# From the last projected tile to the first expert of a one-core hybrid decoder step: the order of the copies, the last two exponentials, the logit shifts and the router's parts

## The chip, the cores and the metric

One core of one Trainium2 chip runs the whole step as one program. The metric is the device time of one execution in microseconds (us); lower is better. Times inside the profile count from the first instruction of the profiled execution.

## What is computed

One layer of a decoder over 1024 prompt tokens (with 16 learned tokens ahead of them) and 8 x 8 sample tokens: a mixer (forgetting attention, a state-space group, causal pooling), an output projection, a layer norm, a router and a mixture of 16 experts of which each token takes two, and a second layer norm. The change lies between the output projection and the first expert, which the reference writes so (cut):

```python
def post_norm_block(x, mix, w_out, ln1_g, ln1_b, w_router, b_router, w_gate, w_up, w_down, ln2_g, ln2_b):
    h = layer_norm(ALPHA * x + mix @ w_out, ln1_g, ln1_b)
    f = moe(h.reshape(-1, D_MODEL), w_router, b_router, w_gate, w_up, w_down).reshape(h.shape)
    return layer_norm(ALPHA * h + f, ln2_g, ln2_b)

def moe(h, w_router, b_router, w_gate, w_up, w_down):
    aff = jax.nn.sigmoid(h.astype(f32) @ w_router.astype(f32))
    biased = aff + b_router.astype(f32)
    ...  # the best of four groups of experts, and the best two of its four experts
    w_sel = w_sel / w_sel.sum(-1, keepdims=True)
    ...
    hid = jax.nn.silu(a) * b * gates[..., None].astype(h.dtype)
    return jnp.einsum('nef,efd->nd', hid, w_down)
```

## The kernel before

Every engine has its own instruction list, written by hand, and runs it strictly in that order; the lists meet only at semaphores (`wait_ge`, `then_inc`). The tokens are cut into NT = 9 tiles: tiles 0 to 7 hold 128 tokens of the prompt, tile 8 (NT - 1) the 64 sample tokens. All matmuls are in float32.

For each tile t TensorE projects it in four quarters (`project`, L2254; L2249 for tile 8), DVE adds the residual (`residual`, L2917; `residual_samples`, L2923) and takes mean and variance (`measure`, L2929 to L2932). TensorE turns the tile on its side (`turn`, L2266) and ScalarE copies it out (`x_turned`, L2664). ScalarE takes the square root of the variance (`deviation`, L2650), DVE forms scale and shift (`scale_shift`, L2937 and L2938), ScalarE centres the tile (`centre`, L2656), DVE multiplies it by the gain (`gained`, L2943), and POOL adds the norm's shift (L2862). The router's logits are made from the turned tile before the norm: TensorE makes four parts (`route_parts`, L2286), ScalarE copies them (`take_parts`, L2671), TensorE adds them (`route`, L2292), DVE applies the norm's scale and shift to the 16 logits of a token (`shift_logits`: L2948 first, with both inputs in SBUF, then L2951, which reads the sum from PSUM), and ScalarE takes the exponential (`take_logits`, L2675) of which DVE makes the sigmoid in `choose`. TensorE works one tile ahead: while it projects tile t, the other engines finish tile t - 1.

ScalarE's functions come in tables. Exp and Sqrt lie in different ones, and the program loads a table (ACT_TABLE_LOAD) wherever the next function in the list is not in the one loaded; two dummy activations on one column (L2742, L2747) set where that happens around the last tile.

Experts are filled in four batches of tiles, the last of which is tiles 7 and 8. For it `choose(3)` (from L3011 on DVE) picks two experts per token, `ranks(3)` counts on TensorE (L2302 to L2307), `slots(3)` turns ranks into rows of a buffer in HBM (DVE, ending at L3072), and POOL scatters the tokens there (`scatter`, L2855, four issues). The first two experts' main rows come from tiles 0 to 6 alone (loaded by SP, L2131), so TensorE turns them (`turn_rows`, L2419) and starts on expert 0's gate and up (`gate_or_up`, L2428) before the last batch is chosen. After expert 0 and 1's down projections (L2458) it takes up the rows left over, which SP reloads (L2141) once the last scatter has landed, and then expert 2 and the rest, with weights that SP streams in. For tile 8 DVE does the norm's end by itself in two operations, L3156 (subtract the mean, times gain, both inputs in SBUF) and L3161.

The order around the change, before. TensorE: `project(8)` with `turn(7)` and `route_parts(7)` between its quarters, `route(7)`, `turn_rows(0)`, `turn(8)`, the first half of expert 0's gate, `route_parts(8)`, a quarter of the gate, `route(8)`, the last quarter, `turn_rows(1)`, expert 0's up, `ranks(3)`. ScalarE: ..., `take_parts(7)`, `take_logits(7)`, dummy Sqrt, `copy_rows(0)` (L2717; the gate waits for it through `s_xc`), `x_turned(8)`, `deviation(8)`, dummy Exp, `take_parts(8)`, `take_logits(8)`, `copy_rows(1)`. DVE: `measure(7)`, `scale_shift(7)`, `residual_samples`, `measure(8)`, `gained(7)`, `shift_logits(7)`, `scale_shift(8)`, L3156, `shift_logits(8)`, `choose(3)`, L3161, `slots(3)`.

Of the kernel before, what the change touches and what calls it, by code (L numbers as in the profile page):

```python
# [23 lines left out]
ACT = mybir.ActivationFunctionType  # L24
# [71 lines left out]
def hybrid_step(nc, A, O):  # L96

    ctx = ExitStack()
    with ctx:
# [1707 lines left out]
        with phase() as (mem, block):  # L1807
# [425 lines left out]
            def _(pe):  # L2233
# [189 lines left out]
                def gate_or_up(e, which, js=(0, 1), ks=range(KD)):  # L2423
                    w = (gate_w, up_w)[which](e)
                    n = MAIN if e < FIRST else CAP
                    for j in js:
                        for k in ks:
                            last = T.matmul(bank[gu_bank(e) + which][:, CAP * j:CAP * j + n],  # L2428
                                            w[:, k * DE + j * P:k * DE + (j + 1) * P],
                                            xall[:, e % 5, k, 0:n], start=(k == 0), stop=(k == KD - 1))  # L2430
                    return last
# [99 lines left out]
                pe.wait_ge(s_gw[0], 16)  # L2531
                pe.wait_ge(s_xc, 2)
                pe.wait_ge(s_res, NT)
                gate_or_up(0, 0, js=(0,))
                route_parts(t)
                gate_or_up(0, 0, js=(1,), ks=range(0, 4))
                route(t)
                gate_or_up(0, 0, js=(1,), ks=range(4, KD)).then_inc(s_gt, 1)
                pe.wait_ge(s_xe[1], 16)
                turn_rows(1, xe[1])  # L2540
                pe.wait_ge(s_uw[0], 16)
# [102 lines left out]
            def _(act):  # L2644
# [22 lines left out]
                def take_parts(t):  # L2667
                    act.wait_ge(s_pa, t + 1)
                    if t >= 2:
                        act.wait_ge(s_lg, t - 1)  # L2670
                    S.copy(part[t % 2], bank[B_LG][:, 0:P]).then_inc(s_pk, 1)  # L2671
# [13 lines left out]
                for t in range(NT):  # L2685
                    d, dec = t // 2, t < BS
                    if dec and t % 2 == 0:
                        keys(d, 0)
                    if t >= 1:
                        x_turned(t - 1)  # L2690
                    if dec and t % 2:
                        act.wait_ge(s_mx, d + 1)
                        if d >= 1:
                            act.wait_ge(s_tt, d)
                        S.activation(pr_, bank[B_SC][:, 0:NK], ACT.Exp, bias=st[:, 0:1],
                                     accum_out=st[:, 1:2]).then_inc(s_ex, 1)
                    if t >= 1:
                        deviation(t - 1)
                        centre(t - 1)
                        take_parts(t - 1)  # L2700
                    if dec and t % 2 == 0:
                        keys(d, 1)
                    elif dec:
                        if t == NT - 2:
                            take_logits(t - 1)
                        act.wait_ge(s_pv, d + 1)
                        act.wait_ge(s_rc, d + 1)
                        if d >= 1:
                            act.wait_ge(s_ot, d)
                        S.activation(wo_s, bank[B_OUT][:, :], ACT.Copy, scale=st[:, 2:3]).then_inc(s_wo, 1)  # L2710
                    if t >= 1 and t != NT - 2:
                        take_logits(t - 1)

                def copy_rows(e):
# [24 lines left out]
                                 bank[gu_bank(e)][:, 0:2 * CAP].rearrange("p (j n) -> p j n", j=2)[:, :, 0:n],  # L2739
                                 ACT.Silu).then_inc(s_si, 1)  # L2740

                S.activation(ln[2][:, 18:19], ident[:, 0:1], ACT.Sqrt).then_inc(s_tl, 1)  # L2742
                act.wait_ge(s_mm, NT)
                copy_rows(0)
                x_turned(NT - 1)
                deviation(NT - 1)
                S.activation(ln[2][:, 19:20], ident[:, 0:1], ACT.Exp).then_inc(s_tl, 1)  # L2747
                take_parts(NT - 1)
                take_logits(NT - 1)
                copy_rows(1)  # L2750
# [159 lines left out]
            def _(dve):  # L2910
# [209 lines left out]
                for t in range(1, NT):  # L3120
                    d, dec = t // 2, t < BS
                    if dec and t % 2:
                        maxima(d)
                    measure(t - 1)
                    scale_shift(t - 1)
                    if t == NT - 1:
                        residual_samples()
                        measure(t)
                    gained(t - 1)
                    if dec and t % 2:  # L3130
                        turned(d)
                    elif dec:
                        new_keys(d)
                    if t == 5:
                        choose(0)
                        weights(0)
                    if t == 6:
                        slots(0)
                    if t == 7:
                        slots(1)  # L3140
                    shift_logits(t - 1)
                    if t == 6:
                        choose(1)
                        weights(1)
                    if t == 7:
                        choose(2)
                    if dec and t % 2:
                        outputs(d)
                    if t == 7:
                        slots(2)  # L3150
                    if t < NT - 1:
                        residual(t)
                scale_shift(NT - 1)
                hs = h_all[0:NSA, NT - 1, :]
                dve.wait_ge(s_ht, 2 * NT)
                V.scalar_tensor_tensor(hs, hs, ln[(NT - 1) % 3][0:NSA, 12:13], gb[0:NSA, 0, :],  # L3156
# [155 lines left out]
```

## Time and profile before

| | |
|---|---|
| device time, three runs | 967.07, 967.51, 971.95 us (median 967.51) |
| span of the profiled execution | 970.1 us (the profile states no other time for it) |
| TensorE (PE) busy | 899.2 us, 93% of the span |
| DVE, ScalarE (ACT), POOL busy | 435.0, 319.1, 214.3 us (45%, 33%, 22%) |
| mean granted TensorE clock | 0.983 of full speed |
| chain that ended last, by engine | PE 39%, DVE 4%, DMA 3%, issue 1% |
| costliest part of that chain, by line | gate and up (L2428) 12%, output projection (L2254) 12%, down (L2458) 5% |

The shares are means over the whole span, over stages that have different limits. What an edit at one place is worth has to be read there: at which moment each engine starts, and what it waited for.

### The profile page before, as it was taken

The page shows a single profiled execution, that of the slowest core. Times are in us where ns is not written, and L with a number is a line of the kernel's source. Part 1 is how long each engine was busy: PE and PEld are TensorE (multiplying, and loading weights), DVE is VectorE, ACT ScalarE, POOL GpSimd, SP SyncE. Part 2 cuts the span into 40 slices and gives each one's busy share as a digit, 9 for nine tenths or more (in the row PEclk, how much of TensorE's full clock was granted, in tenths as well). Part 3 has the DMA queues.
Part 4 walks back from the last instruction along what each step waited for, and adds up shares of the span by engine and source line. Part 5 has one row for each costly group of instructions (what it writes and reads, how often), then busy time and mean ns, then how long its engine had stood idle before and what let it go on. Part 6 is the DMA issues. An engine that isn't in the chain of part 4 may idle for free. (4 is left out here: it accounts for less than half of the span.)

```text
span 970.1 us, 13981 instructions
## 1 busy us (share of the span) xinstructions
PE 899.2 (93%) x5135; PEld 571.8 (59%) x5135; DVE 435.0 (45%) x1303; ACT 319.1 (33%) x652; POOL 214.3 (22%) x297
## 2 busy tenths in 40 slices
PE   5899999999999999999889999997989999999975
PEld 5655645555566565555564545444877887877521
DVE  5589889812344444344643242775700100001157
ACT  6750514622333333234522333324122121121312
POOL 3069200001102145781120000152100000000065
PEclk9999999999999999999999999999999999999988
DMA  9460000363993015421941211158799888967295
GB/s 234 120 229 1 1 1 1 99 218 72 412 426 124 35 45 151 156 109 50 344 155 33 77 45 44 46 200 338 278 318 352 316 307 273 390 224 278 88 345 208
DMA packets 63679, 173.25 MB, mean 179 GB/s; under 512 B 17416, under 2 KB 26687, under 8 KB 58103
## 3 DMA queue, kind: packets, MB, share of 16 engines
q1 hardware_dynamic: 55143, 141.64, 41.8%
q0 software_dynamic: 8368, 30.41, 8.7%
q8 instruction: 43, 0.70, 0.3%
q14 instruction: 29, 0.24, 0.1%
q10 hardware_dynamic: 96, 0.26, 0.1%
HBM read 113.24 MB, written 59.11 MB: 178 GB/s over the span
## 5 line engine op out<-in xcount | busy, mean ns | idle before, releaser
L1496 PE MATMUL banks<-xT,arena 128*128 128x384 f32 (+1 forms) x384 | 123.9, 478 | 6.0 <-DVE mx L1707 4.1
L2254 PE MATMUL banks<-arena,mixT 128*128 128x512 f32 x256 | 116.5, 600 | 0.0
L1496 PEld LDWEIGHTS banks<-xT,arena 128*128 128x128 f32 x384 | 71.6, 190 | 56.9 <-DVE mx L1707 10.8
L1615 ACT ACTIVATE arena<-arena,mx 128x128 f32<-128x128 f32 (+8 forms) x72 | 58.6, 813 | 77.8 <-DVE mx L1707 77.2
L2428 PEld LDWEIGHTS banks<-mixT,arena 128*128 128x128 f32 x576 | 77.6, 190 | 6.8 <-issue 6.7
L2428 PE MATMUL banks<-mixT,arena 128*128 128x160 f32 (+1 forms) x576 | 79.5, 298 | 0.8 <-issue 0.8
L2254 PEld LDWEIGHTS banks<-arena,mixT 128*128 128x128 f32 x256 | 46.8, 192 | 49.1 <-issue 49.1
L2428 PE MATMUL banks<-mixT,v_tok 128*128 128x160 f32 (+1 forms) x448 | 62.9, 302 | 5.0 <-issue 5.0
L2428 PEld LDWEIGHTS banks<-mixT,v_tok 128*128 128x128 f32 x448 | 61.9, 195 | 8.4 <-issue 8.4
L2894 POOL DMA_INDIRECT arena<-y_park,slot_s x17 | 16.1, 948 | 228.7 <-DMA y_park<-arena 223.8
L535 PE MATMUL banks<-mixT,xT 128*128 128x512 f32 x144 | 62.7, 594 | 0.0
L2458 PE MATMUL banks<-arena,mixT 128*128 128x512 f32 x128 | 57.3, 593 | 0.0
L1378 POOL TENSOR_TENSOR diag<-arena,causal 128x128 f32<-128x128 f32 (+1 forms) x72 | 29.9, 432 | 123.5 <-DVE mx L1707 118.3
L462 POOL COPY arena<-arena 32x96 f32<-32x96 f32 (+1 forms) x96 | 45.3, 472 | 49.4 <-DMA x_park<-arena 45.4
L1527 PE MATMUL banks<-ident,arena 128*128 128x128 f32 (+1 forms) x360 | 47.8, 266 | 7.9 <-ACT arena L1615 2.9
L494 PE MATMUL banks<-xT,v_tok 128*128 128x384 f32 (+1 forms) x160 | 50.8, 473 | 1.2 <-issue 1.2
L3169 DVE TENSOR_TENSOR mixT<-mixT,banks 128x320 f32<-128x320 f32 (+1 forms) x16 | 7.7, 478 | 98.2 <-PE banks L2428 98.2
L3192 DVE COPY arena<-banks 128x512 f32<-128x512 f32 x20 | 13.8, 692 | 84.4 <-PE banks L2458 59.8
L1527 PEld LDWEIGHTS banks<-ident,arena 128*128 128x128 f32 (+1 forms) x360 | 36.5, 139 | 24.9 <-issue 9.9
L1516 PE MATMUL banks<-arena 64*128 64x512 f32 (+5 forms) x240 | 49.3, 512 | 1.6 <-DVE mx L1707 1.6
L1707 DVE CUSTOM_DVE_ANT_0 arena<-banks,arena 128x512 f32<-128x512 f32 (+4 forms) x64 | 36.1, 586 | 29.2 <-PE banks L1516 29.0
L1542 PE MATMUL banks<-arena,v_tok 128*64 128x128 f32 (+1 forms) x720 | 47.6, 268 | 0.0
(436 smaller groups left out, 1349.0 us busy)
## 6 DMA issues: line engine op xcount, KB each, us to landing
arena<-in_w_down SPq DMA_DIRECT2D x16, 1024.0 KB, 8.4
arena<-in_w_gate SPq DMA_DIRECT2D x9, 1024.0 KB, 6.3
arena<-in_w_up SPq DMA_DIRECT2D x9, 1024.0 KB, 9.4
x_slots<-xT SPq DMA_DIRECT2D x4, 2048.0 KB, 14.0
y_park<-xT SPq DMA_DIRECT2D x4, 2048.0 KB, 30.2
y_park<-arena SPq DMA_DIRECT2D x16, 512.0 KB, 4.6
v_tok<-in_w_gate SPq DMA_DIRECT2D x7, 1024.0 KB, 6.0
v_tok<-in_w_up SPq DMA_DIRECT2D x7, 1024.0 KB, 6.6
```

Source lines behind the costliest of these rows:

```text
L462: last = G.tensor_copy(U4[32 * j:32 * j + 32, 4 * m + q, c0:c1], uT[32 * q:32 * q + 32, m, L * c0:L * c1].rearrange("p (c j) -> p c j", j= ...
L494: last = T.matmul(bank[2 + n % 2][:, 0:cn], w[:, k, m * P:(m + 1) * P], xT[:, k, c0:c0 + cn], start=(k == 0), stop=(k == KD - 1))
L535: last = T.matmul(bank[t % 2][:, :], xT[:, k, t * P:(t + 1) * P], w_v[:, k, :], start=(k == 0), stop=(k == KD - 1))
L1496: last = T.matmul(b[:, 0:cn], w[:, k, :], xT[:, k, c0:c0 + cn], start=(k == 0), stop=(k == KD - 1))
L1516: T.matmul(b[0:nq(t), 0:w], qT[i % 2][r, t * P:t * P + nq(t)], kT[i % 2][r, c0:c0 + w], start=True, stop=True).then_inc(s_ring, 1)
L1527: last = T.transpose(b[0:w, j * q:(j + 1) * q], sc[(NT * i + t) % 2][h][0:q, kb * P:kb * P + w], ident[0:q, 0:q])
L1542: last = T.matmul(bank[6 + n % 2][HD * h:HD * h + HD, at:at + q], v_tok[0:w, kb, i * P + h * HD:i * P + h * HD + HD], pt[u % 2][h][0:w, j ...
L1615: S.activation(row, row, ACT.Exp, bias=mx[0:q, 2 * t + h, len(parts(t)) - 1:len(parts(t))], scale=-1.0, accum_out=lsum[0:q, 2 * t + h:2 * ...
L1707: ins = V.tensor_tensor_reduce(sc[(NT * i + t) % 2][h][0:q, k0:k0 + kn], b[0:q, k0 - c0:k0 - c0 + kn], row, -1.0, 3.0e38 if first else mx[ ...
L2254: last = T.matmul(bank[half], mixT[:, k, META + t * P:META + (t + 1) * P], w_oh[half][:, k, :], start=(k == 0), stop=(k == KD - 1))
L2428: last = T.matmul(bank[gu_bank(e) + which][:, CAP * j:CAP * j + n], w[:, k * DE + j * P:k * DE + (j + 1) * P], xall[:, e % 5, k, 0:n], sta ...
L2458: last = T.matmul(bank[out_bank(out_no(e)) + half], hid[e % 6][:, j, 0:MAIN], w_dn[e % 5][:, j * D + 512 * half:j * D + 512 * half + 512], ...
```

## The change

The diff has three places. On TensorE the first part of expert 0's gate ahead of `route_parts(8)` is halved (four of eight blocks of the first column half), the other four go between `route_parts(8)` and `route(8)`, and the whole second column half goes behind `route(8)`. On ScalarE `take_logits(7)` leaves the loop and stands behind the dummy Exp, and the dummy Sqrt is dropped. On DVE, in the last turn of the loop, `shift_logits(7)` and `scale_shift(8)` stand ahead of `gained(7)` instead of behind it.

```diff
--- before.py
+++ after.py
@@ -2531,11 +2531,11 @@
                 pe.wait_ge(s_gw[0], 16)
                 pe.wait_ge(s_xc, 2)
                 pe.wait_ge(s_res, NT)
-                gate_or_up(0, 0, js=(0,))
+                gate_or_up(0, 0, js=(0,), ks=range(0, 4))
                 route_parts(t)
-                gate_or_up(0, 0, js=(1,), ks=range(0, 4))
+                gate_or_up(0, 0, js=(0,), ks=range(4, KD))
                 route(t)
-                gate_or_up(0, 0, js=(1,), ks=range(4, KD)).then_inc(s_gt, 1)
+                gate_or_up(0, 0, js=(1,)).then_inc(s_gt, 1)
                 pe.wait_ge(s_xe[1], 16)
                 turn_rows(1, xe[1])
                 pe.wait_ge(s_uw[0], 16)
@@ -2708,7 +2708,7 @@
                         if d >= 1:
                             act.wait_ge(s_ot, d)
                         S.activation(wo_s, bank[B_OUT][:, :], ACT.Copy, scale=st[:, 2:3]).then_inc(s_wo, 1)
-                    if t >= 1 and t != NT - 2:
+                    if t >= 1 and t < NT - 2:
                         take_logits(t - 1)
 
                 def copy_rows(e):
@@ -2739,12 +2739,12 @@
                                  bank[gu_bank(e)][:, 0:2 * CAP].rearrange("p (j n) -> p j n", j=2)[:, :, 0:n],
                                  ACT.Silu).then_inc(s_si, 1)
 
-                S.activation(ln[2][:, 18:19], ident[:, 0:1], ACT.Sqrt).then_inc(s_tl, 1)
                 act.wait_ge(s_mm, NT)
                 copy_rows(0)
                 x_turned(NT - 1)
                 deviation(NT - 1)
                 S.activation(ln[2][:, 19:20], ident[:, 0:1], ACT.Exp).then_inc(s_tl, 1)
+                take_logits(NT - 2)
                 take_parts(NT - 1)
                 take_logits(NT - 1)
                 copy_rows(1)
@@ -3126,6 +3126,8 @@
                     if t == NT - 1:
                         residual_samples()
                         measure(t)
+                        shift_logits(t - 1)
+                        scale_shift(t)
                     gained(t - 1)
                     if dec and t % 2:
                         turned(d)
@@ -3138,7 +3140,8 @@
                         slots(0)
                     if t == 7:
                         slots(1)
-                    shift_logits(t - 1)
+                    if t < NT - 1:
+                        shift_logits(t - 1)
                     if t == 6:
                         choose(1)
                         weights(1)
@@ -3150,7 +3153,6 @@
                         slots(2)
                     if t < NT - 1:
                         residual(t)
-                scale_shift(NT - 1)
                 hs = h_all[0:NSA, NT - 1, :]
                 dve.wait_ge(s_ht, 2 * NT)
                 V.scalar_tensor_tensor(hs, hs, ln[(NT - 1) % 3][0:NSA, 12:13], gb[0:NSA, 0, :],
```

## Rows read from the trace of the kernel before

**Rows 1.** Timeline of TensorE: start, duration (us), engine, line, operation, [idle before, releaser].

```profile
671.08 1.09 PE L2266 MATMUL banks<-ident,xT 128*128 128x128 f32 x8
677.15 3.75 PE L2428 MATMUL banks<-mixT,v_tok 128*128 128x128 f32 x16 [4.97 <-issue]
680.83 1.03 PE L2286 MATMUL banks<-arena,w_rg 128*32 128x128 f32 x16
...
689.19 0.37 PE L2302 MATMUL banks<-arena,v_tok 128*128 128x16 f32 x2 [0.67 <-DVE arena L3037]
...
705.18 1.17 PE L2419 MATMUL banks<-ident,arena 128*128 128x128 f32 x8 [0.64 <-DMA arena<-x_slots]
707.58 1.17 PE L2419 MATMUL banks<-ident,gb 128*128 128x128 f32 x8 [1.24 <-DMA gb<-x_slots]
```

**Rows 2.** Timeline of ScalarE, from take_logits(7) to the copies of expert 0's rows.

```profile
674.36 0.21 ACT L2675 ACTIVATE el<-shift_l 128x16 f32<-128x16 f32 x1 [3.66 <-DVE shift_l L2951]
674.59 1.28 ACT L2742 ACT_TABLE_LOAD   x1
...
675.99 1.05 ACT L2717 COPY mixT<-banks 128x512 f32<-128x512 f32 x2
```

**Rows 3.** Windows: stretch, length, busy us (instructions) by engine, PEclk, DMA share, GB/s.

```profile
497.40:500.80 3.40, 3.18 (x10) 2.44 (x11) 0.00 (x0) 1.17 (x2) 3.22 (x6) 0.50 0.61 148
...
674.85:681.68 6.83, 4.53 (x32) 4.09 (x32) 1.71 (x4) 4.75 (x9) 1.48 (x1) 0.50 1.00 413
688.00:691.00 3.00, 2.33 (x19) 2.11 (x18) 2.63 (x10) 0.00 (x0) 0.00 (x0) 1.00 0.88 352
```

**Rows 4.** Timeline of DVE, from the last tile's variance to its shifted logits.

```profile
672.69 1.22 DVE L2943 TENSOR_TENSOR xT<-xT,gb 128x1024 f32<-128x1024 f32 x1
673.82 0.23 DVE L2948 SCALAR_TENSOR_TENSOR shift_l<-gsum,ln_st 128x16 f32<-128x16 f32 x1
674.09 0.23 DVE L2951 SCALAR_TENSOR_TENSOR shift_l<-banks,ln_st,shift_l 128x16 f32<-128x16 f32 x1
678.15 0.16 DVE L2937 RECIPROCAL ln_st<-ln_st 128x1 f32<-128x1 f32 x1 [3.83 <-ACT ln_st L2650]
...
678.48 1.26 DVE L3156 SCALAR_TENSOR_TENSOR xT<-xT,ln_st,gb 64x1024 f32<-64x1024 f32 x1
679.68 0.22 DVE L2948 SCALAR_TENSOR_TENSOR shift_l<-gsum,ln_st 128x16 f32<-128x16 f32 x1
683.19 0.23 DVE L2951 SCALAR_TENSOR_TENSOR shift_l<-banks,ln_st,shift_l 128x16 f32<-128x16 f32 x1 [3.29 <-PE banks L2292]
```

**Rows 5.** Landings: gate 0 (657.4), up (667.0, 668.3), scatters (655 on; 693 on).

```profile
DMA to landing us min/median/max: 5.4/5.4/5.4
...
DMA to landing us min/median/max: 6.2/8.6/11.1
...
DMA to landing us min/median/max: 4.3/4.8/5.3
...
DMA to landing us min/median/max: 3.4/3.7/3.8
```

**Rows 6.** Timeline of POOL and DVE, on the first tile (525) and on tile 7 (674).

```profile
525.69 2.35 POOL L2862 TENSOR_TENSOR xT<-xT,gb 128x1024 f32<-128x1024 f32 x1 [21.01 <-DVE xT L2943]
...
525.96 2.11 DVE L2948 SCALAR_TENSOR_TENSOR shift_l<-gsum,ln_st 128x16 f32<-128x16 f32 x1
...
673.99 2.33 POOL L2862 TENSOR_TENSOR xT<-xT,gb 128x1024 f32<-128x1024 f32 x1 [12.05 <-DVE xT L2943]
```

**Rows 7.** One POOL copy, twelve later (ns min/median/max, first and last start), a DVE row.

```profile
L462 POOL COPY arena<-arena x1: 697/697/697, 94.2 to 94.2; 32x84 f32<-32x84 f32 x1
...
L462 POOL COPY arena<-arena x12: 319/329/2877, 95.7 to 101.2; 32x84 f32<-32x84 f32 x12
...
94.62 0.81 DVE L859 TENSOR_TENSOR mixT<-arena,en 128x512 f32<-128x512 f32 x1
```

**Rows 8.** Timeline of TensorE, ahead of the stretch from 497.40 in rows 3.

```profile
497.62 0.66 PE L2324 MATMUL banks<-ident,arena 128*128 128x128 f32 x2 [2.53 <-PEq L117]
```

## The prediction

> **What bounds the kernel now.** I read the page first (TensorE busy 93% of the span, its granted clock at 9 tenths or more nearly everywhere), then the chain of work that ended last around the change, and then each engine's instructions in order of time from 664 to 710 us. The stretch has one large hole. TensorE ends the turn of the last tile (L2266) at 672.17 and starts the first expert's gate (L2428) 4.97 us later, at 677.15 [rows 1]. The profile puts no releaser there, so I looked at what the gate waits for: the expert rows copied by ScalarE. ScalarE sits at take_logits(7) until 674.36, loads the table of Sqrt (1.28 us from 674.59), and only then copies the rows, from 675.99 [rows 2]. The clock then costs a second time: from 674.85 to 681.68 it was granted at 0.50, the 1.2 GHz level; TensorE was busy 4.53 us of that, and half of it, 2.27 us, is what the full level would have saved [rows 3].
>
> What follows is a chain through DVE: the last logits (L2951, 683.19), choose(3), the ranks on TensorE (L2302, 689.19, after 0.67 us idle), slots(3), the scatter by POOL, and the reload of rows for which TensorE waits 0.64 us at 705.18 and 1.24 us at 707.58 [rows 1, 4]. TensorE's own work between ranks and reload is nearly as long as that chain: if TensorE alone is late it has 0.64 + 1.24 = 1.88 us to spare. From 705 on everything is ordered by these events, so a shift of the logits shifts the rest.
>
> **The change, part by part.**
>
> ScalarE. The wait of take_logits(7), its Exp table load and the dummy Sqrt with its load leave the front of the queue. The Sqrt table stays loaded from deviation(7). copy_rows(0) now follows the transposes, which end before 671.08 [rows 1]; two copies take 1.05 together [rows 2], so by my estimate the second ends at 671.6. x_turned(8) follows the turn of tile 8 (ends 672.17) by another half of that: 672.75. deviation(8) needs the variance, which DVE ends at about 672.75 (the next operation there starts at 672.69 [rows 4]); I allow it 0.25 (take_logits, of sixteen columns, took 0.21 [rows 2]): 673.05. Behind it stand the one Exp load of 1.28 and the dummy [rows 2], then take_logits(7) and take_parts(8), at about 674.85. Moving take_logits(7) there costs nothing: choose(3) needs its result only later, and its 0.21 us lie in front of a take_parts that still has 0.8 us to spare (below).
>
> TensorE. The gate can start at 672.1: its weights landed 5.4 us after 657.4, and the up weights of experts 0 and 1 land 6.2 and 11.1 us after 667.0 and 668.3 [rows 5], where they will be wanted at 678 and 687. At the half clock 16 of these matmuls took 3.75 us [rows 1], so eight at full clock take 0.94. The gate runs eight to 673.0, waits until 673.25 for the shifted logits of tile 7 (below), then come route_parts(8) at half of its 1.03 us [rows 1], eight more to 674.75, and route(8) at 674.9, when the part copy is there. Its logits are in the bank at about 675.3. Splitting the gate in another place adds no instruction.
>
> DVE. shift_logits(7) goes ahead of gained(7): 672.69 + 0.27 + 0.23 = 673.2 [rows 4]. scale_shift(8) follows at 673.1 to 673.2; 0.33 us later, by the distance of L2937 and L3156, comes gained(7): start 673.45, 1.13 to the next start (672.69 to 673.82), so L3156 starts at 674.6 and ends, after 1.26, at 675.85. shift_logits(8) follows at 675.8, and its second half, L2951, 0.27 later: 676.05 against 683.19 before [rows 4]. That alone is a gain of 7.1 us, and DVE, not route(8) at 675.3, sets it.
>
> POOL. This is the part that I charge to the change. gained(7) releases POOL's addition of the shift (L2862, 2.33 us). Before, it ran from 673.99 while DVE waited for the deviation [rows 4, 6]; that idle time was its cover. Now gained(7) ends at 674.7 and L3156 and L2948 stand right behind it. On an earlier tile L2862 ran at 525.69 and L2948, whose inputs both lie in SBUF, took 2.11 us instead of 0.22 and ended 0.03 after POOL [rows 4, 6]; L2951, with one input in PSUM, took its normal 0.23 beside the L2862 at 673.99. So the two engines exclude each other. L3156 starts 0.15 us ahead of POOL and runs; POOL waits. Who is next at 675.85? In the first stage a POOL copy begun at 94.2 took 0.697 us where the median of twelve a little later is 0.329; it ended at 94.9, inside a DVE operation that had started at 94.62 and ran 0.81 [rows 7]. So the waiting POOL went in between two DVE operations, and the later one waited. (The longest of those twelve, 2.877 us, was held off longer, so DVE can also keep the turn.) So L2948 waits for 2.3 us less 0.1 of start: L2948 ends at 678.1, L2951 starts at 678.15, and the gain falls from 7.1 to 5.05. Bounds: nothing lost (the two do not meet) and 2.55 us (POOL goes first, L3156 behind it); if DVE keeps the turn for L2948, choose(3) starts against POOL and 1.6 are lost. I take 2.1, the case nearest to the row at 94.2.
>
> The Trainium skill, page "SBUF — State Buffer", section "SBUF: two separate sides", speaks against this order too: a DVE operation with two SBUF inputs and a POOL operation that reads SBUF share one port pair, the first to start holds it for its whole instruction, and the other blocks. The 2.11 us agree with it; without such a rule the sum would be 7.1.
>
> TensorE again. After route(8) the gate's other 16 (1.87), turn_rows(1) (about 1) and the 32 of up (3.75) end at 681.6, and ranks(3) waits for choose(3) until 684.1 (689.19 less 5.05): a new hole of 2.5 us. After 2.53 us idle at 497.62 the clock was at 0.50 for 3.4 us [rows 3, 8], so I expect it here too. It would cost 1.7 us of TensorE's work, inside the 1.88 to spare, and perhaps 0.1 on the ranks themselves. Bounds: 0, and for a fall as long as now (6.83 [rows 3]) 3.4 less 1.88, so 1.5.
>
> SP and DMA. load_down(2) is released by route_parts(8) some 8 us earlier; it stands behind weights that keep the DMA busy until 691 in any case. The scatter starts at 693.2 less 5.05, 688.1, where the DMA share from 688 to 691 was 0.88 [rows 3]; before it had an idle DMA. Its landing took 3.8 us at most before and 5.3 at most under load [rows 5]: bounds 0 and 1.5 us. I take 0.2, as the last two of four issues, 1.3 us apart, fall when the weights are nearly through.
>
> Sum: 7.1 - 2.1 - 0.2 = 4.8 us, against a profiled span of 970.1, so 965.3. That span is 2.6 us above the median. Part of the gain is the half clock, and had it lasted 3.4 us (to 678.25), as at 497 us, it would have cost 0.55 rather than 2.27, 1.7 less to win. For a typical execution I take off a quarter of that, 0.4, and forecast 967.5 - 4.4, rounded to 963.0.
>
> **Rivals.**
> - POOL does not get in the way. L3156 and POOL overlap, or L2948 slips in, as each other tile's small operations partly do. The gain is 7.1 less up to 1.0 for the scatter, which then meets the weights at 686, less 0 to 0.4 for the clock: 6 to 7, 960.5 to 961.5. Against it: the 2.11 us row. Chance 0.15.
> - The table is not where I think. If the loads are placed so that Sqrt is loaded again ahead of deviation(8), 1.28 us [rows 2] come on the path and 3.5 us of the 4.8 are left; less a long clock fall in the new hole (1.5), or less the whole 1.7 for a short one before, or both, it is 0.3 to 2.9: 964.6 to 967.2. This is also the case that the change does not do what it says. Chance 0.12.
> - Slower: the clock. The new hole stands ahead of some 14 us of dense work on TensorE (gate, up and two down projections, between the ranks at 689.2 and the wait at 705.2 before). Each us that the clock then stays at the 1.2 GHz level costs 0.5. To eat the 4.8 and the 1.88 it would have to last 13.4 us; at 20 us the kernel is 3.3 us slower, 970.8. Both rows show it back after 3.4 and 6.8 us [rows 3], so this has 0.05.
>
> **How the numbers follow.** The forecast (POOL in between or just behind L2948, 3.0 to 5.6 us gained, 962 to 964.5) has 0.68. The range takes in the first rival below and most of the second above, with the spread of the runs: 960.0 to 966.5. This kernel's measurement can tell about 0.5% (4.8 us) from no change, so "faster" begins below 962.7 and the forecast stands just above it: of the 0.68 I put 0.27 below that edge, and with 0.14 of the first rival that makes 0.41. Slower by over 0.5% (above 972.3) is a part of the third rival: 0.03. The rest, 0.56, is the same.
>
> **What would show it.** Right: copy_rows(0) ahead of 672, no hole at 672 to 677 and no clock fall at 675; one ACT_TABLE_LOAD between deviation(7) and silu(0); L2862 (or L2948) stretched beyond 3.2 (or 2) us near 675 to 678; L2951 of the last tile about 5 us earlier than 683.2; TensorE idle 2 to 2.7 us ahead of L2302. Wrong: L2862 at 2.35 and L2948 at 0.22 with L2951 near 676 (first rival); a second table load, or a hole left at 672 (second); a clock of 0.5 beyond 691, with the wait at 705.18 gone (third).

## The result, and the profile after

The changed kernel took 966.14 us (median of ten runs, 962.74 to 969.49) beside 971.93 for the kernel before in the same series (ten runs, 967.07 to 974.52). The ratio is 0.9950 with a 95% interval of 0.9932 to 0.9969: faster by 0.5%, with bounds of 0.31 and 0.68%, or by 3.0 to 6.6 us of 971.93. (The ratios here are estimated from all runs of a series and differ a little from the quotient of the medians, which lie 5.8 us or 0.6% apart.) A second series gave 0.9955 (0.9930 to 0.9979). The forecast was 4.4 us, 0.45%, and it was put down as no change; the size came out nearly as worked out, the call did not, because this difference lies clear of zero.

The part ahead of the change does not take the same time in every execution: residual_samples (L2923) starts at 669.64 us in the profile before, 667.46 in the profile after and 671.26 in a second profile of the same changed kernel. So times are compared from an event ahead of the change, the start of the second operation of scale_shift for tile 7 (L2938), called t0 below. For the kernel before it stands in its timeline with the scatter's first and last issue and with the reload of the rows left over (SyncE, L2141):

```profile
667.75 0.21 DVE L2938 TENSOR_SCALAR ln_st<-ln_st 128x1 f32<-128x1 f32 x1
...
693.21 0.98 POOL L2855 DMA_INDIRECT x_slots<-xT,slot_i  x1 [16.88 <-DVE slot_i L3072]
...
696.97 0.90 POOL L2855 DMA_INDIRECT x_slots<-xT,slot_i  x1 [0.30 <-issue]
...
700.79 1.93 SPq L2141 DMA_DIRECT2D arena<-x_slots  x4
```

The profile after, timeline of ScalarE (start, duration, engine, line, operation, idle before and its releaser):

```profile
668.39 1.07 ACT L2717 COPY mixT<-banks 128x512 f32<-128x512 f32 x2 [1.17 <-PE banks L2419]
...
670.63 0.20 ACT L2650 ACTIVATE ln_st<-ln_st 128x1 f32<-128x1 f32 x1
670.86 1.28 ACT L2746 ACT_TABLE_LOAD   x1
...
672.26 0.20 ACT L2675 ACTIVATE el<-shift_l 128x16 f32<-128x16 f32 x1
672.37 0.24 ACT L2671 COPY arena<-banks 128x128 f32<-128x128 f32 x1
676.21 0.22 ACT L2675 ACTIVATE el<-shift_l 128x16 f32<-128x16 f32 x1 [3.60 <-DVE shift_l L2951]
```

The copies of expert 0's rows no longer stand behind the exponential and the Sqrt table of [rows 2]; there is one table load, and both exponentials come after it. Timeline of VectorE and POOL after:

```profile
665.58 0.21 DVE L2938 TENSOR_SCALAR ln_st<-ln_st 128x1 f32<-128x1 f32 x1
...
671.25 1.22 DVE L2943 TENSOR_TENSOR xT<-xT,gb 128x1024 f32<-128x1024 f32 x1
...
672.38 1.27 DVE L3158 SCALAR_TENSOR_TENSOR xT<-xT,ln_st,gb 64x1024 f32<-64x1024 f32 x1
672.55 3.32 POOL L2862 TENSOR_TENSOR xT<-xT,gb 128x1024 f32<-128x1024 f32 x1 [12.78 <-DVE xT L2943]
...
673.58 2.33 DVE L2948 SCALAR_TENSOR_TENSOR shift_l<-gsum,ln_st 128x16 f32<-128x16 f32 x1
...
675.94 0.23 DVE L2951 SCALAR_TENSOR_TENSOR shift_l<-banks,ln_st,shift_l 128x16 f32<-128x16 f32 x1
...
685.98 0.98 POOL L2855 DMA_INDIRECT x_slots<-xT,slot_i  x1 [10.10 <-DVE slot_i L3072]
...
689.73 0.91 POOL L2855 DMA_INDIRECT x_slots<-xT,slot_i  x1 [0.30 <-issue]
```

POOL's addition, 2.33 us in [rows 6], now shows 3.32: it starts beside L3158 (the L3156 of before) and is held until that ends at 673.65. Then it runs, and L2948, 0.22 us in [rows 4], lasts 2.33 and ends as POOL does, at 675.9. The last logits (L2951) come 10.36 us after t0; before they came 15.44 after it (683.19 - 667.75), so 5.08 earlier, where 5.05 was predicted. The Trainium skill, page "SBUF — State Buffer", section "SBUF: two separate sides", describes such an exclusive hold between a VectorE operation with two SBUF inputs and a POOL operation; the rows agree in both directions, 1.0 us of waiting on POOL's side and 2.1 on VectorE's.

Timeline of TensorE after:

```profile
669.83 1.06 PE L2428 MATMUL banks<-mixT,v_tok 128*128 128x128 f32 x8
671.16 0.65 PE L2286 MATMUL banks<-arena,w_rg 128*32 128x128 f32 x16 [0.27 <-DVE shift_l L2951]
...
681.96 0.37 PE L2302 MATMUL banks<-arena,v_tok 128*128 128x16 f32 x2 [2.57 <-DVE arena L3037]
...
698.77 1.05 PE L2419 MATMUL banks<-ident,arena 128*128 128x128 f32 x8
700.99 1.16 PE L2419 MATMUL banks<-ident,gb 128*128 128x128 f32 x8 [1.17 <-DMA gb<-x_slots]
...
728.97 1.16 PE L2419 MATMUL banks<-ident,arena 128*128 128x128 f32 x8 [2.42 <-DMA arena<-x_slots]
```

The hole of 4.97 us in [rows 1] is gone; the gate runs in the cover of the norm. The predicted new hole ahead of the ranks is there, 2.57 us (2.5 predicted). Windows after, for the clock behind it (columns as in [rows 3]), the scatter's landing and the reload:

```profile
683.11:686.51 3.40, 3.40 (x16) 3.40 (x17) 2.93 (x16) 0.00 (x0) 0.53 (x1) 0.50 1.00 412
```
```profile
DMA to landing us min/median/max: 4.3/4.6/5.0
```
```profile
694.21 1.90 SPq L2141 DMA_DIRECT2D arena<-x_slots  x4
```

The clock fell to 0.50 for 3.40 us, as it had after 2.53 us idle in [rows 3, 8]. It cost nothing at the reload: the rows left over are turned at 698.77 with no wait in front, and for the next rows TensorE still waits 1.17. (In the second profile of this kernel the 1.17 is not there; TensorE stands 0.56 us behind ScalarE's copy, L2725. So the time to spare was about used up.) The ranks are 5.06 us earlier from t0 (16.38 against 21.44), the last scatter issue 5.07 (24.15 against 29.22), but the reload only 4.41 (28.63 against 33.04). The difference, 0.66 us, went into the landing: a median of 4.6 where [rows 5] has 3.7. The limit that the experiments below bring out shows first in this small term.

### The profile page after: what moved, and what is told of

Read it like the earlier page. It is cut to its first block and busy times, and to the rows that moved or that the text cites. A ratio compares the mean times of both kernels' runs of the same rounds, so it can differ in the third digit from the quotient of the medians.

```text
span 966.0 us, 13978 instructions
## 1 busy us (share of the span) xinstructions
PE 897.4 (93%) x5135; PEld 570.3 (59%) x5135; DVE 437.1 (45%) x1303; ACT 316.4 (33%) x649; POOL 212.8 (22%) x297
## 5 line engine op out<-in xcount | busy, mean ns | idle before, releaser
L462 POOL COPY arena<-arena 32x96 f32<-32x96 f32 (+1 forms) x96 | 42.8, 446 | 47.0 <-DMA x_park<-arena 43.0
L2862 POOL TENSOR_TENSOR xT<-xT,gb 128x1024 f32<-128x1024 f32 x8 | 19.8, 2476 | 129.3 <-DVE xT L2943 129.3
```

The costliest lines, as they stand in the source:

```text
L462: last = G.tensor_copy(U4[32 * j:32 * j + 32, 4 * m + q, c0:c1], uT[32 * q:32 * q + 32, m, L * c0:L * c1].rearrange("p (c j) -> p c j", j= ...
```

## The experiments

One table first. Each time is counted from t0 of its own profile; "end" is the end of the last expert's down projection. A single profile can be off by some 3 us at the end (the changed kernel twice: 243.27 and 240.48), so the ends are read only with the waits that make them, and the totals only by their intervals.

| kernel | last scatter issue | landing, median | reload | end | ratio to before (95%) |
|---|---|---|---|---|---|
| before | 29.22 | 3.7 | 33.04 | 244.60 | |
| changed | 24.15 | 4.6 | 28.63 | 243.27 | 0.9950 (0.9932 to 0.9969) |
| changed, again | 24.14 | 4.5 | 28.42 | 240.48 | 0.9955 (0.9930 to 0.9979) |
| ScalarE's part alone | 23.64 | 4.8 | 28.43 | 240.55 | 0.9966 (0.9945 to 0.9986) |
| VectorE's part undone | 23.63 | 5.0 | 28.65 | 240.56 | 0.9959 (0.9935 to 0.9984) |
| little POOL addition | 23.35 | 7.2 | 30.47 | 242.88 | 0.9967 (0.9945 to 0.9989) |
| gain early | 22.15 | 6.8 | 29.05 | 241.58 | 0.9962 (0.9942 to 0.9982) |
| gain early, down weights late | 22.13 | 4.2 | 26.10 | 239.08 | 0.9957 (0.9938 to 0.9976) |
| changed, down weights late | 24.13 | 3.7 | 27.93 | 242.88 | 0.9963 (0.9943 to 0.9983) |
| changed, gain and bias last | 24.24 | 4.4 | 28.41 | 239.38 | 0.9951 (0.9929 to 0.9973) |
| gain early, both moves | 22.14 | 4.6 | 26.67 | 237.60 | 0.9926 (0.9903 to 0.9949) |

### The changed kernel again

> The changed kernel once more, for a second profile of it and a second interval. Theory: POOL's addition of tile 7 takes about 3.3 us again, L2948 of tile 8 about 2.3, and L2951 of tile 8 starts 8.5 us after residual_samples (L2923), as against 13.55 in the kernel before; ratio 0.995. Open: TensorE waited 2.42 us for the rows of expert 4 and 0.76 for those of expert 5, where the kernel before waited 0.93 and nothing. If that belongs to the change, both waits return at that size; if it is drift of the DMA, the sum of the two lies elsewhere, between 0.5 and 4 us.

967.38 us beside 970.67. Every time up to the reload repeats within 0.22 us. The wait for expert 4's rows, 2.42 us at 728.97 in the first profile, is not there; the only wait for rows later on is this one:

```profile
744.28 1.16 PE L2419 MATMUL banks<-ident,arena 128*128 128x128 f32 x8 [0.46 <-DMA arena<-x_slots]
```

So the chain up to the reload belongs to the kernel, and what the rows of experts 4 and 5 take on top varies between executions.

### Is it the port that holds the gain back?

The theory of the prediction was that 2.1 us are lost to POOL. Four kernels take it away or let another operation bear it. The first makes POOL's last addition tiny (it leaves out the norm's shift for tile 7 but for eight columns):

```diff
+                    if t == NT - 2:
+                        G.tensor_tensor(h_all[:, t, 0:8], h_all[:, t, 0:8], gb[:, 1, 0:8], ALU.add).then_inc(s_h, 1)
```

> Leaves out POOL's addition of the norm's shift for tile 7 but for 8 of 1024 columns; all else as changed. Theory (POOL and DVE exclude each other): L2948 of tile 8 falls from 2.33 to 0.23 us, L2951 starts 6.4 us after L2923, the hole ahead of the ranks falls from 2.57 to about 0.5 us and the clock does not fall there; the kernel is 1.5 to 2 us faster than the changed one, ratio to before 0.993. Rival (the stall of L2948 has another cause): L2948 stays above 2 us and nothing changes. Second rival (what is won here is lost at the DMA-bound loads of experts 2 to 5): the chain is 2.1 us earlier at the ranks and the total is that of the changed kernel, 0.995.

L2948 is back at 0.22 us, but the ranks come only 0.79 us earlier after L2923 than in the changed kernel (13.70 against 14.49) and not 2.1, as expert 0's rows were themselves late in this execution (TensorE waited 1.51 us for them). The total did not gain: 0.9967. The reload came later, at 30.47, with a landing of 7.2 us, and TensorE waited 4.86 us for it. The section on the scatter says why.

The second undoes VectorE's part alone (shift_logits and scale_shift behind `gained` again):

```diff
-                        shift_logits(t - 1)
-                        scale_shift(t)
                     gained(t - 1)
...
-                    if t < NT - 1:
-                        shift_logits(t - 1)
+                    shift_logits(t - 1)
...
+                scale_shift(NT - 1)
```

> The DVE part alone undone: gained(7) ahead of shift_logits(7) and scale_shift(8) again, ScalarE and TensorE as changed. Theory (POOL's addition is paid in either order): POOL starts 1.0 us earlier, L3156 takes the stall in place of L2948, route_parts(8) is about 1.1 us later but not on the path, and L2951 of tile 8 starts 8.2 us after L2923, 0.3 earlier than changed; total within 0.5 us of the changed kernel, ratio 0.995. Rival (the earlier shift is what gains): L2951 starts at 9.5 or later, ratio 0.996 to 0.997.

The third leaves only ScalarE's part of the change (TensorE's and VectorE's undone):

```diff
-                gate_or_up(0, 0, js=(0,), ks=range(0, 4))
+                gate_or_up(0, 0, js=(0,))
                 route_parts(t)
-                gate_or_up(0, 0, js=(0,), ks=range(4, KD))
+                gate_or_up(0, 0, js=(1,), ks=range(0, 4))
                 route(t)
-                gate_or_up(0, 0, js=(1,)).then_inc(s_gt, 1)
+                gate_or_up(0, 0, js=(1,), ks=range(4, KD)).then_inc(s_gt, 1)
```

> ScalarE's part alone: the DVE and TensorE parts undone. Theory: the whole gain comes from ScalarE's list, so L2951 of tile 8 starts 8.2 to 8.6 us after L2923 and the ratio is 0.995, as changed. Rival (the split of the gate matters): route(8) comes last instead of DVE, L2951 at 9 us or later, ratio 0.996 to 0.997.

Its timeline of VectorE and POOL, and of TensorE:

```profile
675.77 2.35 POOL L2862 TENSOR_TENSOR xT<-xT,gb 128x1024 f32<-128x1024 f32 x1 [12.06 <-DVE xT L2943]
...
676.33 2.86 DVE L3156 SCALAR_TENSOR_TENSOR xT<-xT,ln_st,gb 64x1024 f32<-64x1024 f32 x1
679.12 0.22 DVE L2948 SCALAR_TENSOR_TENSOR shift_l<-gsum,ln_st 128x16 f32<-128x16 f32 x1
...
685.39 0.37 PE L2302 MATMUL banks<-arena,v_tok 128*128 128x16 f32 x2 [1.84 <-DVE arena L3037]
...
702.24 1.16 PE L2419 MATMUL banks<-ident,arena 128*128 128x128 f32 x8 [1.50 <-DMA arena<-x_slots]
```

Here POOL is first and L3156 pays, 1.60 us over its 1.26 of [rows 4]. Both kernels have their logits 0.5 us earlier than the changed kernel (7.97 and 7.96 after L2923 against 8.47, a little earlier than either expectation) and their last scatter issue 0.5 us earlier, and in both the reload comes at the same time, 28.43 and 28.65. So what the change brings is in ScalarE's list; the parts on TensorE and VectorE add nothing that these runs can tell (0.9966 and 0.9959 beside 0.9955).

The fourth puts tile 7's gain ahead of residual_samples, so that POOL's addition runs beside operations that do not exclude it:

```diff
                     if t == NT - 1:
+                        gained(t - 1)
                         residual_samples()
                         measure(t)
                         shift_logits(t - 1)
                         scale_shift(t)
-                    gained(t - 1)
+                    else:
+                        gained(t - 1)
```

> Changed kernel, but gained(7) stands right behind scale_shift(7), ahead of residual_samples. Theory (POOL and DVE exclude each other only where a DVE operation has both inputs in SBUF): POOL's addition of tile 7 runs beside residual_samples (one input in PSUM) and measure(8) (one input) and takes 2.35 us again, L2948 of tile 8 takes 0.22, residual_samples starts 0.85 us later, and L2951 of tile 8 starts 8.3 us after L2938 of tile 7 where the changed kernel has 10.4; the hole ahead of the ranks is under 0.5 us and the clock does not fall there; 1 to 1.7 us faster than the changed kernel. Rival (any DVE operation on SBUF is held up): L2923 or L2929 is stretched to above 2 us, and L2951 is at 10 or later.

Its timelines of POOL, VectorE, TensorE and SyncE, and the landing:

```profile
669.41 2.36 POOL L2862 TENSOR_TENSOR xT<-xT,gb 128x1024 f32<-128x1024 f32 x1 [8.66 <-DVE xT L2943]
...
674.21 0.22 DVE L2948 SCALAR_TENSOR_TENSOR shift_l<-gsum,ln_st 128x16 f32<-128x16 f32 x1
674.93 0.23 DVE L2951 SCALAR_TENSOR_TENSOR shift_l<-banks,ln_st,shift_l 128x16 f32<-128x16 f32 x1 [0.50 <-PE banks L2292]
...
684.97 0.98 POOL L2855 DMA_INDIRECT x_slots<-xT,slot_i  x1 [13.20 <-DVE slot_i L3072]
...
695.63 1.72 SPq L2141 DMA_DIRECT2D arena<-x_slots  x4
...
699.87 1.97 PE L2419 MATMUL banks<-ident,arena 128*128 128x128 f32 x8 [3.58 <-DMA arena<-x_slots]
```
```profile
DMA to landing us min/median/max: 6.2/6.8/7.3
```

The port loss is gone entirely: POOL at 2.36, L2948 at 0.22, the logits 8.35 us after t0 where the changed kernel has 10.36. There is no hole ahead of the ranks and no fall of the clock there. And the reload is 0.4 us later than in the changed kernel: the scatter, issued 2.0 us earlier, landed 2.2 us later after its issue, and TensorE waited 3.58 us. This is the chain of the first rival, and it ends at 0.9962, where 1 to 1.7 us below the changed kernel were expected. The theory that the port sets the gain fell here.

### What the scatter waits for

The DMA view by queue shows it. q1 carries the weights (issued by SyncE), q0 POOL's scatter; columns are packets, MB and the share of the sixteen engines. In the kernel with the gain early, stretches 686 to 688, 688 to 690 and 690 to 692:

```profile
q1 hardware_dynamic: 166, 0.78, 97.5%
...
q1 hardware_dynamic: 136, 0.50, 78.9%
q0 software_dynamic: 41, 0.17, 20.4%
...
q0 software_dynamic: 208, 0.78, 95.4%
q1 hardware_dynamic: 17, 0.06, 7.5%
```

The scatter was issued at 684.97. In half-microsecond stretches its first packets appear in 689.0 to 689.5, when the weights are about through. Before, with an idle DMA, the scatter issued at 693.21 moved its first packets in 694.7 to 695.2, some 1.5 us after its issue. So here it stood about 2.5 us behind weights that had been queued earlier. The Trainium skill, page "DMA: Bandwidth & Descriptors", section "Queues, rings and completion order", says that each DMA engine takes turns between the queues that have work, a packet at a time. By that, and with the 1.5 us above, the scatter should by estimate have had part of the engines from about 686.5; the row for 686 to 688 has none of its packets, and the measurement decides.

From the first scatter packet to the reload it takes about the same in these three kernels: before 700.79 - 694.7 = 6.1, gain early 695.63 - 689.25 = 6.4, changed 694.21 - 687.9 = 6.3 (the starts are known to half a microsecond). The kernel with little POOL addition fits: SyncE issued expert 2's gate weights 3.93 us after t0 there, in the changed kernel 1.97, the first scatter packets came in 693.5 to 694.0, and the reload at 700.03, though the ranks were earlier. So the theory is that the reload can't come sooner than some 6 us after the weights of expert 2 are through, whatever the ranks do. The last 1024 KB of these are expert 2's down weights. The test is to load them behind the reload:

```diff
                 load_up(2)
-                load_down(2)
                 load_rest(0)
                 load_rows(2)
+                load_down(2)
                 load_down(3)
```

On the kernel with the gain early:

> The version whose vector list has the gained multiplication early (gained_early), and besides this the load of expert 2's down weights (1024 KB) behind load_rest(0) and load_rows(2) in SyncE's list instead of ahead of them. Theory (the weights of expert 2 hold the last scatter back: the DMA share is 1.0 up to about 692 us in gained_early, and the scatter landed after 6.9 us): 1024 KB at the 420 GB/s of that stretch are 2.4 us less ahead of the scatter, so the landing falls from 6.9 to 4 to 5 us, the reload starts about 26.5 to 27 us after the start of tile 7's L2938 instead of 29.05, and TensorE's wait at load_rest's rows falls from 3.58 to 1 to 1.5 us. Rival (the scatter's own course takes 7 us when it is issued early, whatever the weights do): landing 6.5 to 7, reload at 28.5 to 29. Total: 1 to 2.4 us below gained_early by the theory if nothing later waits for the down weights, equal by the rival.

Windows (columns as in [rows 3]), the queues in 687.0 to 687.5, landing, and the timelines of SyncE and TensorE:

```profile
688.80:690.80 2.00, 2.00 (x15) 1.62 (x14) 1.83 (x6) 0.00 (x0) 1.29 (x2) 1.00 0.99 365
690.80:692.80 2.00, 2.00 (x6) 0.95 (x5) 1.79 (x12) 0.00 (x0) 0.00 (x0) 1.00 0.72 201
692.80:694.80 2.00, 2.00 (x6) 0.81 (x6) 1.56 (x7) 0.58 (x1) 0.00 (x0) 1.00 0.10 29
```
```profile
q1 hardware_dynamic: 22, 0.12, 60.4%
q0 software_dynamic: 11, 0.05, 22.2%
```
```profile
DMA to landing us min/median/max: 4.0/4.2/4.7
```
```profile
693.46 1.97 SPq L2141 DMA_DIRECT2D arena<-x_slots  x4
...
697.84 1.16 PE L2419 MATMUL banks<-ident,arena 128*128 128x128 f32 x8 [0.78 <-DMA arena<-x_slots]
...
727.30 1.16 PE L2419 MATMUL banks<-ident,arena 128*128 128x128 f32 x8 [2.07 <-DMA arena<-x_slots]
```

The same scatter, issued at the same 18.4 us after t0, moves its first packets in 687.0 to 687.5, again some 1.5 us after its issue (685.74), and lands in 4.2 instead of 6.8 us; by the windows the DMA is nearly idle from 692.8; the reload moves from 29.05 to 26.10, and TensorE's wait for it falls from 3.58 to 0.78. The scatter was held by the weights: shown. On the changed kernel itself:

> The changed kernel with only the load of expert 2's down weights moved behind load_rest(0) and load_rows(2). By the theory that the weights set the floor of the reload, the floor goes, and then the 2.1 us which the pair POOL and VectorE costs ahead of L2951 count again: the reload starts 27 to 27.5 us after tile 7's L2938 (28.6 in the changed kernel), with a landing of 3.8 to 4.2 us, 0.5 to 1 us later than in d2_late. By the rival (the weights are not what holds the scatter) it stays at 28.4 to 28.7 with a landing of 4.5 to 5.

```profile
692.82 2.95 SPq L2141 DMA_DIRECT2D arena<-x_slots  x4
```

The landing is 3.7 (3.4 to 3.8), the very range that [rows 5] has for an idle DMA, and the reload comes at 27.93. That is 1.83 us later than in the kernel with both the gain early and the down weights late (26.10). So once the weights are out of the way the port's 2.1 us do count; with the weights in front they are covered. The expected reload, 27 to 27.5, was missed by 0.4.

Neither total can be told from the changed kernel's (0.9957 and 0.9963); the 1 to 2.4 us expected of the first did not come. The row at 727.30 shows one place where the gain can go: TensorE waits 2.07 us for expert 4's rows (2.00 in the other kernel). These stand in SyncE's queue behind 1 MB of gain and bias of the last layer norm.

### The next wait: rows behind gain and bias

The two loads were moved to two places. First to the end of the loop turn e = 13, on the changed kernel and on the one with the gain early:

```diff
-                sp.wait_ge(s_xt, 2 * turn_no(3) + 2)
-                sp.dma_start(gb[:, 0, :], bcast_rows(A["ln2_g"][0], P)).then_inc(s_g2[0], 16)
-                sp.dma_start(gb[:, 1, :], bcast_rows(A["ln2_b"][0], P)).then_inc(s_g2[1], 16)
                 for e in range(3, E):
...
                     store(e - 1)
+                    if e == E - 3:
+                        sp.wait_ge(s_xt, 2 * turn_no(3) + 2)
+                        ...  # the same two loads
```

> Changed kernel, but the two loads of the second norm's gain and shift (0.5 MB each as they land) go out in the loop turn of expert 13 and not ahead of expert 4's rows. Theory (the stretch from the first expert to expert 5 is bound by the DMA, and its queue works in order): TensorE's wait for the rows of expert 4, 0.93 us before and 2.42 us in the changed kernel's first profile, falls to zero, that for expert 5 to at most 0.3; 0.5 to 2.4 us faster than the changed kernel, ratio 0.993 to 0.9945. Rival (those waits are drift): they vary as before and the total is that of the changed kernel.

> The changed kernel with both edits of the next two runs: gained(7) ahead of residual_samples, and the two loads of the second norm's gain and shift (SP) moved from ahead of expert 4's rows to the loop turn of expert 13. Theory: the two gains add, about 1.5 us at the ranks and 0.5 to 2.4 us at the rows of expert 4; ratio to before 0.991 to 0.993 where the changed kernel has 0.995. Rival (what is won ahead of expert 2 is lost at the DMA again): 0.994 to 0.996.

970.95 us, ratio 0.9994 (0.9976 to 1.0011), and 971.93 us, 1.0011 (0.9986 to 1.0036): the gain of the change is gone. The waits at experts 4 and 5 went as meant, but now the rows of the last expert, 15, stand behind the two loads: SyncE issues these at 880.75 and 881.23 and the rows at 881.70. TensorE's timeline of the first:

```profile
891.15 1.38 PE L2420 MATMUL banks<-ident,arena 128*128 128x128 f32 x8 [2.96 <-DMA arena<-x_slots]
```

The other has 2.20 us there. Whether these waits are the whole loss (0.4 and 0.5% of the total beside the same kernels without the move, some 4 to 5 us) stays open: the ends, 244.38 and 243.51, beside 243.27 and 240.48 of the changed kernel, are within what single profiles differ by. The second place is the turn e = 14, behind the rows of expert 15, with no rows left to delay:

> The changed kernel with the two loads of the last layer norm's gain and bias (1 MB in all) moved from in front of expert 4's rows to the loop turn of e = 14, behind the rows of expert 15. Theory (these loads only delay the rows of experts 4 and 5, and at e = 14 no rows are queued behind them): TensorE's waits at experts 4 and 5 go, 0.5 to 2.4 us, and none comes at experts 14 and 15, so 0.5 to 2.5 us below the changed kernel. Rival (the stream of weights has no slack at any place, so that 1 MB costs its 2.4 us wherever it stands): the same time as the changed kernel within 0.5 us, with a new wait of 2 to 3 us at the last expert's weights.

> Both together on gained_early: down weights of expert 2 behind the reload, gain and bias at e = 14. If both theories hold, the gains add: 1.5 to 4.5 us below the changed kernel, ratio to the kernel before 0.990 to 0.994. If the weights' stream is what the experts are bound by, the earlier start is given back in waits for weights within the first experts, and the ratio stays at 0.995 to 0.997.

On the changed kernel (966.23 us, 0.9951) no wait for rows of experts 4, 5, 14 or 15 is left in TensorE's timeline, and the end, 239.38, lies 1.1 to 3.9 us ahead of the changed kernel's two profiles. Its total is still the changed kernel's: the 0.5 to 2.5 us expected did not come, nor did the wait at the last expert by which the rival explained that, so why not stays open. With both moves and the gain early the kernel takes 964.18 us (six runs, 962.08 to 965.97) beside 972.35, ratio 0.9926 (0.9903 to 0.9949). From 690 to 910 us, one wait of TensorE for rows is left:

```profile
699.21 1.16 PE L2420 MATMUL banks<-ident,arena 128*128 128x128 f32 x8 [1.19 <-DMA arena<-x_slots]
```

By its one profile it gains 7.00 us at the end (237.60 against 244.60), by its ratio 7.2 (0.0074 x 972.35), as expected if the gains add. It is the fastest of all these and 0.5 to 1.0% faster than the kernel before; its interval still overlaps the changed kernel's. In its own series all its six runs lie below the medians of the kernels with one move alone (966.23 with gain and bias last, 967.63 with the down weights late) and with the gain early and the down weights late (967.11). Which of the three edits can be spared was not tested further.

### Filling the hole ahead of the ranks

```diff
-                ranks(3)
...
-                gate_or_up(1, 0).then_inc(s_gt, 1)
+                gate_or_up(1, 0, js=(0,))
+                ranks(3)
+                gate_or_up(1, 0, js=(1,)).then_inc(s_gt, 1)
```

> Changed kernel, but the first column half of expert 1's gate stands ahead of ranks(3) on TensorE and fills 1.9 of the 2.57 us of the hole there. Theory (TensorE is not what the reload waits for): the hole falls to 0.7 us, the clock does not fall, the ranks start 14.5 us after L2923 as before, the down projections start 2 to 4 us earlier, TensorE then waits that much longer for the reloaded rows, and those of expert 2 are turned 32.9 to 33.6 us after L2923 as in the changed kernel. Rival (the clock's fall is what costs): expert 2's rows are turned 1 us or more earlier, below 32.

One run, 969.14 us. No hole and no fall of the clock at the ranks; but TensorE waited 3.32 us for the reload instead. In this execution expert 0's rows were 1.9 us late, and the ranks came 16.59 us after L2923, not 14.5. So it suggests, and does not show, that filling that hole only moves the wait; for the total it is inconclusive.

## Why the prediction was right, and where it was wrong

- **ScalarE, TensorE, VectorE**: right. The logits came 5.08 us earlier (5.05 predicted), the hole at 677 went, and one table load stayed, so the second rival did not come. What the prediction did not see is that ScalarE's part alone gives all of it, as far as these runs can tell. (In the second rival the 2.9 us do not follow from its terms: 3.5 less 1.5 are 2.0, and 3.5 less only the 0.4 for the clock are 3.1.)
- **POOL and the port**: right as a row (L2948 2.33, L2862 3.32, POOL between the two VectorE operations, as read from [rows 7]). Wrong as a term of the total: its removal was worth nothing, because the scatter then waited for the weights. The first rival, which kept 6 to 7 us by charging at most 1.0 for that meeting, had its chain in the kernel with the gain early: ranks 7.02 us earlier (14.42 against 21.44), reload only 3.99. The meeting cost 3.0, not 1.0. That the sum came near all the same is in part luck: without the 2.1 us the reload would have come no sooner (29.05 with the gain early, 28.63 as changed), so the term stood in for a limit that the prediction had not seen.
- **Scatter against weights**: taken as 0.2 from bounds of 0 and 1.5; it was 0.66 and 0.45 in the two profiles, inside the bounds. The DMA share of 0.88 in [rows 3] was read as a load that slows the landing a little; it was a queue that the scatter's packets stood behind. The step should have asked when the weights end, and added the 6 us from the first packet to the reload.
- **The new hole and the clock**: right, 2.57 us and one fall of 3.40 at no cost to the rows left over, with the time to spare used up in one of two profiles. The slower rival did not come.
- **The last step is the one that failed**: the prediction held that the measurement can tell about 0.5% (4.8 us) from no change. From 4.8 it took 0.4 for a typical clock, came to 4.4, and so forecast no change. The reload moved by 4.4 and 4.6 us in the two profiles, and the ratio gave 0.9950, 4.9 us, the edge itself. The bound was too wide for this measurement: its interval came out at 0.19% or 1.8 us to either side, which tells even 0.45% from nothing. Whether the 0.4 was due was not tested, as no run isolates the length of the fall at 675 in the kernel before; a forecast that close to its own edge should not have rested on it.
- **The absolute time**: 963.0 was 4.4 below 967.51, but the kernel before had a median of 971.93 over ten runs. That 966.14 still lies inside the range of 960.0 to 966.5 says little; only the difference is a test of the working.

## What to carry to other kernels

When a chain is shortened, look at what its last transfer will then run into: here a scatter issued into queued weights did not go slower, it stood behind them, and what was saved ahead of it was paid back in the landing (issued 2.0 us earlier, landed 2.2 us later). Find the time at which the queue runs dry, and move what nobody needs yet (here 1 MB of down weights, and 1 MB of gain and bias) behind what the next step waits for; here neither move changed the total alone, and only the two together with the earlier gain came out lower (0.9926). And judge a part by undoing it alone: of three edits, one made all of the gain that these runs can tell.

## What was unexpected in the hardware

- The scatter's landing time by its last issue after t0: 3.7 us at 29.22 (idle DMA), 4.4 to 5.0 at 23.6 to 24.2, 7.2 at 23.35 (little POOL addition, its weights late), 6.8 at 22.15; with the down weights moved, 3.7 at 24.13, and 4.2 and 4.6 at 22.1. While weights were queued in the kernel with the gain early, no packet of it moved for 2 us (686 to 688 above).
- The clock does not fall by the length of the hole alone: in front of the ranks it fell for 3.4 us after 2.57 us idle (changed kernel) and after 0.94 us (VectorE's part undone), and not after 1.84 us (ScalarE's part alone). What decides it, no run here shows.
- POOL's addition was not held by operations of VectorE that read PSUM or a single input: it took 2.36 us beside residual_samples (L2923, one input in PSUM) and the statistics of L2929, in the kernel with the gain early.
